# Sample-row scores of a differential attention laid out in four strips of keys on 128 partitions, and their softmax joined per head

## The chip, the cores and the metric

The kernel runs on all 8 cores of one Trainium2 chip, one launch, nothing exchanged between cores. The metric is the device time of the slowest core in microseconds.

## The reference, cut to what matters

One layer with two streams: 1024 prompt frames, and 32 sample frames that follow 128 cached ones. The part that the change touches is the differential attention: 4 heads, two maps each, keys and queries of 128 features.

```python
def diff_core(q, k, v, mask, lam):
    s = einsum('bqhmd,bkhmd->bhmqk', q, k) * DA_DK ** -0.5      # per head h, map m
    if mask is not None:
        s = where(mask, s, finfo(float32).min)
    p = softmax(s, axis=-1)
    a = p[:, :, 0] - lam * p[:, :, 1]
    return einsum('bhqk,bkhe->bqhe', a, v)
# prompt: mask = key chunk <= query chunk (64 frames a chunk)
# sample: keys = 128 cached + 32 own, no mask
```

Everything is float32.

## The kernel before

Each core owns one block of 128 prompt rows and 4 of the 32 sample rows. Beside its 128 own rows it carries an extra tile of 34 rows: the 32 sample frames (its own four last) and the two prompt frames ahead of its block, which the convolution needs later. Of the 34, only the last 8 (columns 26 to 33) feed attention outputs. Queries lie as `q_t` [128 features, map, 162], with columns 0 to 33 the extra tile and 34 to 161 the own block. Keys lie as `k_t` [128, map, 1186]: 34 extra, 128 own, 896 of the seven other blocks, 128 cached.

The score stage comes after retention. It runs over 4 heads of 2 maps (n = 0 to 7), and twelve gate projections (`gate(i)`, 32 products of 136 columns each, all but the last in one PSUM bank) are put between its steps by hand, so that TensorE has work while VectorE and ScalarE do the softmax. The order on TensorE for head h is: `scores(2h)`, a gate, for h above 0 `turn_weights` of head h-1 rounds 0 and 1, a gate, rounds 2 and 3, then `scores(2h+1)`, a gate. After the last head one more gate, then `weighed(0)`, the turning of head 3 in two parts about `weighed(1)`, and the other weighed sums.

`scores(n)` (L786) makes the own rows' scores as two products of 512 columns, and the extra rows' scores as two of 512 and one of 34 columns, with 128 query columns stationary, of which 34 rows of the result are read. A float32 product is two instructions on TensorE, a transpose one.

On VectorE, per map: mask added to the own scores (L1537), row maximum (L1539), the same for the extra rows (L1541, L1543) over 34 partitions by 1058 columns. ScalarE then takes the exponentials with the negated maximum as bias and sums them (L1221 own, L1224 extra), in the order gate copy, `softmax(2h)`, gate copy, `softmax(2h+1)`. When both maps of a head are there, VectorE divides and subtracts (L1548 to L1552), first the own rows, then the extra rows, each raising `a_done`.

`turn_weights` (L801) turns the weights by TensorE transposes, 17 a head in four rounds over two PSUM banks: 8 of the own rows (L813, L815) and 9 of the extra rows (L819 to L823). ScalarE copies each round out rounded (L1198 to L1204) and VectorE subtracts that to get the low part (L1513, L1516). The queues of VectorE and ScalarE are in order: an instruction that waits holds all behind it.

Of the kernel before, what the change touches and what calls it, by code (L numbers as in the profile page):

```python
# [86 lines left out]
def group_steps(pair):  # L87
# [9 lines left out]
    if pair < 2:  # L97
# [37 lines left out]
ROUNDS = [[("past", 0), ("past", 1), ("past", 2)], [("past", 3), ("past", 4), ("past", 5)],  # L135
          [("past", 6), ("own", 0), ("cache", 0)], [("e", 0)]]

LOW_ROUNDS = 3
# [17 lines left out]

CST, _at = {}, 0
for _n, _w in (("g_mix", 8), ("g_ffn", 8), ("g_ple", 8), ("g_dn", 2), ("lam", 4), ("dec_past", NB * HEADS), ("gq", P), ("gk", P),
               ("cos", TILES * 64), ("sin", TILES * 64), ("ident", P), ("conv_w", 3 * 2 * FT), ("conv_b", 2 * FT),
               ("conv_init", 8 * FT), ("flag", 1), ("kd_own", HEADS), ("kd_halo", HEADS), ("kd_run", HEADS),  # L160
               ("qd", HEADS * Q), ("d_own", HEADS * P), ("d_e", HEADS * Q), ("mask_own", KT * P), ("mask_e", KEYS - P)):
    CST[_n] = (_at, _w)
    _at += _w
# [17 lines left out]
def kernel_program(nc, t):  # L181
    with ExitStack() as ctx:
# [67 lines left out]
        e_e = sb("e_e", [E, 2, KEYS - P])  # L250
# [75 lines left out]
        def bc(v, n):  # L326
# [6 lines left out]
            o_ssq o_rt or_done st_done st_new s_st sc_own sc_e sm_own sm_e mx_own mx_e ex_own ex_e a_done at_done at_ev  # L333
# [238 lines left out]
        def _(pe):  # L572
# [212 lines left out]
            def scores(n):  # L785
# [5 lines left out]
                if n:  # L791
                    pe.wait_ge(S["sm_e"], n)
                else:
# [5 lines left out]
            def turn_weights(h, rounds):  # L799

                pe.wait_ge(S["a_done"], 2 * h + 2)  # L801
                if h == HEADS - 1 and 0 in rounds:
                    pe.wait_ge(S["gate_ev"], 12)
                for r in rounds:
                    n = 4 * h + r
                    if n >= 2:
                        before, r_before = divmod(n - 2, 4)
                        pe.wait_ge(S["at_ev"], n - 1)
                        pe.wait_ge(S["al_done"], LOW_ROUNDS * before + min(r_before + 1, LOW_ROUNDS))
                    for j, (kind, b) in enumerate(ROUNDS[r]):  # L810
                        out = ps[:, 5 + n % 2, j * QW:(j + 1) * QW]
                        if kind == "past":
                            pe.transpose(out[:, E:QW], e_own[:, map_slot(h, 0), (b + 1) * P:(b + 2) * P], ident)  # L813
                        elif kind == "own":
                            pe.transpose(out[:, E:QW], e_own[:, map_slot(h, 0), 0:P], ident)  # L815
                    for j, (kind, b) in enumerate(ROUNDS[r]):
                        out = ps[:, 5 + n % 2, j * QW:(j + 1) * QW]
                        if kind == "past":
                            last = pe.transpose(out[:, 0:E], e_e[:, map_slot(h, 0), b * P:(b + 1) * P], ident[0:E, 0:E])  # L819
                        elif kind == "cache":  # L820
                            last = pe.transpose(out[:, 0:E], e_e[:, map_slot(h, 0), NB * P:NB * P + PAST], ident[0:E, 0:E])
                        elif kind == "e":
                            last = pe.transpose(out[0:E, 0:E], e_e[:, map_slot(h, 0), NB * P + PAST:KEYS - P], ident[0:E, 0:E])  # L823
                    last.then_inc(S["at_done"], 1)

            def weighed(n):
# [7 lines left out]
                for b in range(KT):  # L834
                    if n == 2 and b in (0, 3, 6):
                        pe.wait_ge(S["at_ev"], 4 * HEADS - 3 + b // 3)
                        pe.wait_ge(S["al_done"], LOW_ROUNDS * (HEADS - 1) + 1 + b // 3)
# [6 lines left out]
                if n == 2:  # L844
                    pe.wait_ge(S["at_ev"], 4 * HEADS)
# [6 lines left out]
            def gate(i):  # L852

                if i == 11:
                    pe.wait_ge(S["at_ev"], 4 * HEADS - 5)
                    pe.wait_ge(S["al_done"], LOW_ROUNDS * (HEADS - 1))
# [20 lines left out]
            turn_weights(HEADS - 1, (0, 1))  # L877
            weighed(1)
            turn_weights(HEADS - 1, (2, 3))
# [88 lines left out]
        def _(act):  # L968
# [220 lines left out]
            def weights_out(h, rounds):  # L1189
                for r in rounds:  # L1190
                    n = 4 * h + r
# [3 lines left out]
                    for j, (kind, b) in enumerate(ROUNDS[r]):  # L1195
                        src = ps[:, 5 + n % 2, j * QW:(j + 1) * QW]
                        if kind == "past":
                            last = act.activation(a_t[:, b, h, :], src[:, Q0:QW], ACT.Copy, scale=inv[:, b:b + 1])  # L1198
                        elif kind == "own":
                            last = act.activation(a_t[:, OWN, h, 8:Q], src[:, E:QW], ACT.Copy, scale=inv[:, OWN:OWN + 1])  # L1200
                        elif kind == "cache":
                            last = act.activation(a_c[:, h, :], src[:, Q0:E], ACT.Copy)
                        else:
                            last = act.activation(a_e[0:E, h, :], src[0:E, Q0:E], ACT.Copy, scale=inv[0:E, ET:TILES])  # L1204
                    last.then_inc(S["at_ev"], 1)

# [11 lines left out]
            def softmax(n):  # L1218
# [5 lines left out]
                act.activation(e_e[:, slot, :], e_e[:, slot, :], ACT.Exp, bias=st[0:E, 82 + m:83 + m],  # L1224
                               accum_out=st[0:E, 88 + m:89 + m]).then_inc(S["ex_e"], 1)
# [7 lines left out]
            for h in range(HEADS):  # L1233
                gate_out(next(filled))
                if h:
                    weights_out(h - 1, (0, 1))
                    gate_out(next(filled))
                    weights_out(h - 1, (2, 3))
# [6 lines left out]
            gate_out(next(filled))  # L1245
            ax_out(0)
            weights_out(HEADS - 1, (0, 1))
            weights_out(HEADS - 1, (2, 3))
# [64 lines left out]
        def _(dve):  # L1313
# [191 lines left out]
            def weights_low(h, rounds):  # L1505

                for r in rounds:
                    n = 4 * h + r
                    dve.wait_ge(S["at_ev"], n + 1)
                    for j, (kind, b) in enumerate(ROUNDS[r]):  # L1510
                        src = ps[:, 5 + n % 2, j * QW:(j + 1) * QW]
                        if kind == "past":
                            last = dve.scalar_tensor_tensor(a_lo(h)[:, b, :], src[:, Q0:QW], inv[:, b:b + 1],  # L1513
# [309 lines left out]
```

## Time and profile before

| | us |
|---|---|
| median of 2 runs (654.17 to 655.54) | 654.86 |
| the profiled execution | 654.19 |
| its span on the slowest core (others 650.9 to 652.2) | 652.4 |
| score stage, 293.29 to 383.53 | 90.2 |
| of which first head / each of three more / tail | 14.8 / 20.8 / 13.1 |

The span runs from the first to the last instruction; 1.8 us of the execution's own time lie outside it. Rows name the engine, the line of the kernel, the operation, and output <- inputs. PE is TensorE's products, PEld its weight loads, DVE is VectorE, ACT ScalarE. The end of a product is modelled and overlaps the next, so the pace of products is read from starts. All products go through one helper line, L574; they are told apart by the names of their operands.

### The profile page before, as it was taken

To read this page: it belongs to the slowest core of one execution; us is meant where nothing else is said; L and a number is where in the kernel's file an instruction comes from. 1 tells how busy PE (TensorE), PEld (TensorE's weight loads), DVE (VectorE), ACT (ScalarE), POOL (GpSimd) and SP (SyncE) were. 2 spreads that over 40 slices of the span, in tenths; PEclk is the share of its full clock that TensorE was granted. 3 is DMA by queue.
4 is the path that set the end of the run, shared out by engine and by line. 5 is a ranking of instruction groups with operands and counts; after the bars stand their busy time and mean duration, and the time that the engine had idled before them with its cause. 6 is when DMAs were issued, how large, how long until landed. Compare 5 with 4: busy or idle time off the path is not lost.

```text
span 652.4 us, 11030 instructions; the slowest of 8 cores (650.9 to 652.4 us)
## 1 busy us (share of the span) xinstructions
PE 638.6 (98%) x4454; PEld 583.5 (89%) x4454; DVE 340.5 (52%) x671; ACT 232.4 (36%) x607; POOL 104.4 (16%) x155
## 2 busy tenths in 40 slices
PE   8999999999999999999999999999999999999997
PEld 7888887789778888997787899999999999999997
DVE  4878858975997221057887742203322465563103
ACT  2653437573765431123434545301000333231012
POOL 0585314522441000110000000000000100000000
PEclk9999999999999999999999999999999999999999
DMA  8736203320534303633534510033688788888893
GB/s 234 225 117 194 64 1 104 112 97 5 192 116 145 113 1 115 208 130 130 193 130 135 189 66 1 1 91 123 225 286 273 282 288 276 290 251 253 284 306 122
DMA packets 19442, 103.81 MB, mean 159 GB/s; under 512 B 2242, under 2 KB 2786, under 8 KB 12096
## 3 DMA queue, kind: packets, MB, share of 16 engines
q1 hardware_dynamic: 17856, 96.39, 44.8%
q0 software_dynamic: 1536, 6.73, 3.0%
q8 instruction: 35, 0.57, 0.3%
q14 instruction: 15, 0.12, 0.0%
HBM read 100.19 MB, written 2.92 MB: 158 GB/s over the span
## 4 chain that ended last, share of the span: by engine, by line
PE 82%; DVE 12%; ACT 3%; issue 2%; DMA 1%; ACTq 0%; DVEq 0%; POOLq 0%
PE ps L574 79%; DVE turned L1425 2%; DMA cst<-in_cst 1%; DVE rot L1424 1%; DVE z L1400 1%; ACT sq_z L1015 1%; PE ps L677 1%; ACT z L1024 1%; ACT w_hi L1084 1%; DVE dkp L1438 1%; DVE turned L1429 1%; DVE dkp L1437 1%; PE ps L813 1%; DVE dkp L1434 1%; DVE rot L1432 1%
## 5 line engine op out<-in xcount | busy, mean ns | idle before, releaser
L574 PE MATMUL ps<-ho,wbuf 128*128 128x136 f32 (+1 forms) x1024 | 131.2, 287 | 2.0 <-ACT fm L983 1.1
L574 PEld LDWEIGHTS ps<-ho,wbuf 128*128 128x128 f32 x1024 | 127.2, 189 | 2.6 <-issue 2.4
L574 PE MATMUL ps<-xn,wbuf 128*128 128x136 f32 x832 | 97.0, 279 | 0.0
L574 PEld LDWEIGHTS ps<-xn,wbuf 128*128 128x128 f32 x832 | 96.7, 190 | 0.0
L471 POOL TENSOR_TENSOR xs_lo<-xt,xs_hi 128x512 fp32r<-128x512 f32 x42 | 64.0, 1538 | 112.5 <-ACT xs_hi L1100 112.5
L574 PE MATMUL ps<-w_hi,xs_hi 128*128 128x512 f32 x168 | 68.0, 404 | 1.6 <-issue 1.6
L574 PE MATMUL ps<-w_hi,xs_lo 128*128 128x512 f32 x168 | 66.1, 393 | 0.0
L574 PE MATMUL ps<-w_lo_dk,xs_hi 128*128 128x512 f32 x112 | 44.1, 394 | 0.0
L574 PE MATMUL ps<-hid,wbuf 128*128 128x136 f32 x352 | 40.9, 279 | 0.0
L574 PEld LDWEIGHTS ps<-hid,wbuf 128*128 128x128 f32 x352 | 40.8, 190 | 0.0
L574 PEld LDWEIGHTS ps<-w_hi,xs_hi 128*128 128x128 f32 x168 | 31.6, 188 | 8.6 <-issue 1.8
L574 PEld LDWEIGHTS ps<-w_hi,xs_lo 128*128 128x128 f32 x168 | 31.5, 188 | 7.5
L574 PE MATMUL ps<-a_t,x_hi 128*128 128x272 f32 (+1 forms) x128 | 38.1, 298 | 0.0
L574 PE MATMUL ps<-a_t,x_lo 128*128 128x272 f32 (+1 forms) x128 | 36.7, 287 | 0.0
L574 PE MATMUL ps<-a_low,x_hi 128*128 128x272 f32 (+1 forms) x128 | 36.7, 287 | 0.0
L1294 ACT ACTIVATE cv<-u,cst 128x134 f32<-128x134 f32 x44 | 19.5, 491 | 46.2 <-DVE u L1616 46.2
L1015 ACT ACTIVATE sq_z<-ps,st 128x128 f32<-128x128 f32 x56 | 19.8, 366 | 30.8 <-PE ps L574 30.8
L574 PE MATMUL ps<-k_t,q_t 128*128 128x512 f32 (+1 forms) x80 | 30.4, 526 | 0.0
L1100 ACT ACTIVATE xs_hi<-xt 128x512 fp32r<-128x512 f32 x42 | 25.8, 633 | 11.0 <-PE ps L574 10.9
L574 PEld LDWEIGHTS ps<-k_t,q_t 128*128 128x128 f32 x80 | 14.5, 189 | 15.7 <-issue 15.4
L1624 DVE SCALAR_TENSOR_TENSOR cv<-u,cst,cv 128x134 f32<-128x134 f32 x88 | 27.3, 350 | 0.8
L1612 DVE TENSOR_TENSOR u<-ps,inv_b 128x272 f32<-128x272 f32 x22 | 9.7, 442 | 30.9 <-PE ps L574 30.8
(254 smaller groups left out, 1087.5 us busy)
## 6 DMA issues: line engine op xcount, KB each, us to landing
wbuf<-in_w SPq DMA_DIRECT2D x55, 1024.0 KB, 5.9
wbuf<-in_w SPq DMA_DIRECT2D x32, 512.0 KB, 5.6
wbuf<-in_w SPq DMA_DIRECT2D x16, 704.0 KB, 5.6
xt<-in_x_past SPq DMA_DIRECT2D x7, 512.0 KB, 7.9
x_rows<-in_x_rows SPq DMA_DIRECT2D x7, 512.0 KB, 4.0
cst<-in_cst POOLq DMA_DIRECT2D x1, 2023.5 KB, 10.3
x_rows<-in_x_rows SPq DMA_DIRECT2D x1, 1024.0 KB, 6.8
cst<-in_cst SPq DMA_DIRECT2D x1, 768.0 KB, 5.9
```

The costliest lines, as they stand in the source:

```text
L471: pool.tensor_tensor(lo[:, :, :], xt[:, tile, half * HALF:(half + 1) * HALF, :], hi[:, :, :].bitcast(F32), ALU.subtract).then_inc(S["xsl_d ...
L574: return pe.matmul(out, lhs, rhs, start=start, stop=stop)
L677: last = pe.transpose(ps[:, 3 + j % 2, m * P:m * P + r], src[0:r, m * P:(m + 1) * P], ident[0:r, 0:r])
L813: pe.transpose(out[:, E:QW], e_own[:, map_slot(h, 0), (b + 1) * P:(b + 2) * P], ident)
L1015: last = act.activation(sq_z[0:r, cut], src[:, cut], ACT.Square, scale=token_scale, accum_out=st[0:r, 64 + 4 * (j % 2) + m:65 + 4 * (j % 2 ...
L1024: last = act.activation(z[:, n % 2, cut], src[:, cut], ACT.Copy, scale=scal[:, tile * HEADS + h:tile * HEADS + h + 1])
L1084: act.activation(four(w_hi, k), w[:, k, :, :], ACT.Copy, scale=col("g_mix", k)).then_inc(S["wh_done"], 1)
L1100: act.activation(x_ring[j % X_RING][0][:, :, :], xt[:, tile, half * HALF:(half + 1) * HALF, :], ACT.Copy).then_inc(S["xsh_done"], 1)
L1294: act.activation(cv[:, g % 3, half, 2:Q], u[:, g % 3, half, 2:Q], ACT.Identity, bias=col("conv_b", j), scale=col("conv_w", 4 * FT + j)).th ...
L1425: out = dve.tensor_tensor(dst.rearrange("p (m n) -> p m n", m=4), src.rearrange("p (m n) -> p m n", m=4), bc(table[:, 0, :], 4), ALU.mult)
L1612: dve.tensor_tensor(u[:, g % 3, :, :], pair_bank(5 + g % 3), bc(inv_b[:, 0, 0:Q], 2), ALU.mult).then_inc(S["u_cp"], 1)
L1624: last = dve.scalar_tensor_tensor(v, u[:, g % 3, half, tap:Q - 2 + tap], col("conv_w", tap * 2 * FT + 2 * g + half), v, ALU.mult, ALU.add)
```

## The change

The extra rows' scores no longer lie as 34 rows by 1058 columns. A window of 32 query columns (2 to 33) is the stationary operand, and the 1024 keys of past and cache are split in four strips of 256; strip j goes to partitions 32j to 32j+31 of one PSUM bank, by a product whose output lies on those 32 partitions alone. The 34 extra keys are made by one product with 128 stationary columns ahead of them, and masked in all strips but the first. So the extra rows become 128 partitions by 290 columns in one bank, of which maps alternate between two. The exponentials take each strip's own maximum, so maxima and sums are joined per head by new steps: the negated maxima are turned into two rows (`maxima_in_rows`), the least over strips is taken and copied four times (`least_of_parts`), turned back (`least_in_columns`), the gap to it is exponentiated (`gap_to_least`, `parts_exp`), the sums are scaled (`share_of_parts`) and added over strips by a product with a 128 by 128 table of ones and zeros (`sums_of_parts`), and the weights formed (`e_weights`). The turning goes from 17 transposes in four rounds to 11 in three: 8 own in two rounds, and 3 of the extra rows in a third, whose results `e_weights_out` and `e_weights_low` spread over the blocks. The constants shrink by 640 columns. On-chip buffers keep their total size.

```diff
@@ scores(n), TensorE @@
-                if n:
-                    pe.wait_ge(S["sm_e"], n)
+                if n >= 2:
+                    pe.wait_ge(S["sm_e"], n - 1)
...
-                for b in range(2):
-                    mm(ps[:, 2 + b, :], q_t[:, n, 0:P], k_t[:, n, QW + 512 * b:QW + 512 * (b + 1)], True, True)
-                mm(ps[:, 4, 0:E], q_t[:, n, 0:P], k_t[:, n, 0:E], True, True).then_inc(S["sc_e"], 1)
+                window = q_t[:, n, WINDOW:WINDOW + 32]
+                mm(ps[:, 3 - n % 2, 2 * P:EW], q_t[:, n, WINDOW:WINDOW + P], k_t[:, n, 0:E], True, True)
+                for j in range(4):
+                    last = mm(ps[32 * j:32 * (j + 1), 3 - n % 2, 0:2 * P], window, k_t[:, n, QW + 2 * P * j:QW + 2 * P * (j + 1)], True, True)
+                last.then_inc(S["sc_e"], 1)
@@ new, TensorE @@
+            def turned_round_free(n):
+                if n >= 2:
+                    pe.wait_ge(S["at_ev"], n - 1)
+                    pe.wait_ge(S["al_done"], n - 1)
...
+            def turn_e(h):
+
+                n = TURN_ROUNDS * h + len(ROUNDS)
+                pe.wait_ge(S["ae_done"], h + 1)
+                turned_round_free(n)
+                for j in range(2):
+                    pe.transpose(ps[:, 5 + n % 2, j * P:(j + 1) * P], e_e[:, 2 * h % 4, j * P:(j + 1) * P], ident)
+                pe.transpose(ps[0:E, 5 + n % 2, 2 * P:3 * P], e_e[:, 2 * h % 4, 2 * P:EW], ident).then_inc(S["at_done"], 1)
+
+
+            def maxima_in_rows(h):
+                pe.wait_ge(S["mx_e"], 2 * h + 2)
+                if h:
+                    pe.wait_ge(S["summed_in"], h)
+                at_max = 100 + 2 * (h % 2)
+                pe.transpose(ps[0:2, 4, 0:P], st[:, at_max:at_max + 2], ident).then_inc(S["mt_done"], 1)
+
+            def least_in_columns(h):
+                pe.wait_ge(S["least_done"], h + 1)
+                pe.transpose(ps[:, 4, P:P + 2], least[0:2, :, :].rearrange("p j n -> p (j n)"), ident[0:2, 0:2]
+                             ).then_inc(S["least_out"], 1)
+
+            def sums_of_parts(h):
+                pe.wait_ge(S["share_done"], h + 1)
+                mm(ps[:, 4, P + 2:P + 4], c("fold"), st[:, 112:114], True, True).then_inc(S["summed"], 1)
@@ order on TensorE @@
                 scores(2 * h)
+                if h:
+                    least_in_columns(h - 1)
                 gate(next(filled))
                 if h:
-                    turn_weights(h - 1, (0, 1))
+                    turn_own(h - 1)
+                    sums_of_parts(h - 1)
                     gate(next(filled))
-                    turn_weights(h - 1, (2, 3))
+                    turn_e(h - 1)
                 scores(2 * h + 1)
                 gate(next(filled))
+                maxima_in_rows(h)
             gate(next(filled))
+            least_in_columns(HEADS - 1)
...
             weighed(0)
-            turn_weights(HEADS - 1, (0, 1))
-            weighed(1)
-            turn_weights(HEADS - 1, (2, 3))
+            turn_own(HEADS - 1)
+            sums_of_parts(HEADS - 1)
+            weighed(1, lambda: turn_e(HEADS - 1))
@@ new, VectorE @@
+            def least_of_parts(h):
+                dve.wait_ge(S["mt_done"], h + 1)
+                e(dve.tensor_reduce(least[0:2, 0, :], ps[0:2, 4, 0:P].rearrange("p (j n) -> p n j", j=4), axis=AX_X, op=ALU.min))
+                dve.tensor_copy(least[0:2, 1:4, :], bc(least[0:2, 0, :], 3)).then_inc(S["least_done"], 1)
...
+            def e_weights(h):
+                dve.wait_ge(S["summed"], h + 1)
+                e(dve.reciprocal(st[:, 116:118], ps[:, 4, P + 2:P + 4]))
+                e(dve.tensor_tensor(st[:, 116:118], st[:, 116:118], st[:, 114:116], ALU.mult))
+                e(dve.tensor_tensor(st[:, 117:118], st[:, 117:118], neg_lam, ALU.mult))
+                first, second = e_e[:, 2 * h % 4, :], e_e[:, (2 * h + 1) % 4, :]
+                e(dve.tensor_scalar(second, second, st[:, 117:118], None, ALU.mult))
+                dve.scalar_tensor_tensor(first, first, st[:, 116:117], second, ALU.mult, ALU.add).then_inc(S["ae_done"], 1)
```

On VectorE the own rows' L1548 to L1552 now come first and alone, `least_of_parts(h)` right behind them; `gap_to_least(h-1)` stands behind the own maximum of map 2h, `share_of_parts(h-1)` behind its extra maximum, and `e_weights(h-1)`, the low parts and `e_weights_low(h-1)` ahead of map 2h+1. For head 3, `x_low(1)` stands between `least_of_parts` and `gap_to_least`. On ScalarE `parts_exp(h-1)` comes first in head h, ahead of its first gate copy. All own low parts now cover 128 columns instead of 136.

## Rows read from the trace of the kernel before

**Rows 1.** The page, parts 1 and 2: busy time by engine; TensorE's granted clock in 40 slices.

```profile
PE 638.6 (98%) x4454; PEld 583.5 (89%) x4454; DVE 340.5 (52%) x671; ACT 232.4 (36%) x607; POOL 104.4 (16%) x155
...
PEclk9999999999999999999999999999999999999999
```

**Rows 2.** Stretch, length, busy us (count) of PE, PEld, DVE, ACT, POOL; granted clock, DMA.

```profile
293.29:308.13 14.84, 14.84 (x86) 11.00 (x86) 12.40 (x12) 4.46 (x7) 1.12 (x2) 1.00 0.39 142
308.13:328.91 20.78, 20.78 (x135) 16.30 (x134) 16.49 (x24) 8.31 (x21) 0.00 (x0) 1.00 0.41 152
...
370.40:383.53 13.13, 12.48 (x105) 11.74 (x103) 8.71 (x16) 7.06 (x15) 0.00 (x0) 1.00 0.44 160
```

**Rows 3.** Timeline of TensorE, second head: start us, duration us, instruction, count.

```profile
308.13 3.74 PE L574 MATMUL ps<-k_t,q_t 128*128 128x512 f32 x10
311.71 3.95 PE L574 MATMUL ps<-ho,wbuf 128*128 128x136 f32 x32
315.50 0.49 PE L813 MATMUL ps<-cst,e_own 128*128 128x128 f32 x3
315.92 0.37 PE L819 MATMUL ps<-cst,e_e 34*128 34x34 f32 x3
...
317.00 3.97 PE L574 MATMUL ps<-ho,wbuf 128*128 128x136 f32 x32
320.81 0.27 PE L813 MATMUL ps<-cst,e_own 128*128 128x128 f32 x1
...
321.44 3.84 PE L574 MATMUL ps<-k_t,q_t 128*128 128x512 f32 x10
325.12 3.95 PE L574 MATMUL ps<-ho,wbuf 128*128 128x136 f32 x32
```

**Rows 4.** Timeline at the second head's start: ScalarE and VectorE.

```profile
308.33 0.40 ACT L1216 ACTIVATE gates<-ps 128x272 f32<-128x272 f32 x1 [3.25 <-PE ps L574]
...
309.88 0.17 DVE L1548 RECIPROCAL st<-st 128x2 f32<-128x2 f32 x1 [2.29 <-ACT e_own L1221]
310.08 0.16 DVE L1549 TENSOR_TENSOR st<-st 128x1 f32<-128x1 f32 x1
...
310.28 0.75 DVE L1551 TENSOR_SCALAR e_own<-e_own,st 128x1024 f32<-128x1024 f32 x1
...
311.07 1.28 DVE L1552 SCALAR_TENSOR_TENSOR e_own<-e_own,st 128x1024 f32<-128x1024 f32 x1
...
312.27 0.15 DVE L1548 RECIPROCAL st<-st 34x2 f32<-34x2 f32 x1
```

**Rows 5.** Timeline: a run of 256-column products, and one weight load between 512-column ones.

```profile
268.77 7.07 PE L574 MATMUL ps<-wbuf,u_t 128*128 128x256 f32 x32
...
303.34 0.19 PEld L574 LDWEIGHTS ps<-k_t,q_t 128*128 128x128 f32 x1 [0.24 <-issue]
```

**Rows 6.** Groups of the score stage by form: count, busy us, mean ns, idle before.

```profile
L1543 DVE TENSOR_REDUCE st<-e_e 34x1 f32<-34x1058 f32 x8 | 10.0, 1247 | 0.3
L1541 DVE TENSOR_TENSOR e_e<-ps,cst 34x1058 f32<-34x1058 f32 x8 | 9.9, 1242 | 0.0
...
L823 PEld LDWEIGHTS ps<-cst,e_e 34*34 34x34 f32 x4 | 0.4, 93 | 0.0
```

**Rows 7.** Timeline of the stage's tail, TensorE and VectorE.

```profile
374.09 0.38 PE L574 MATMUL ps<-a_t,x_hi 128*128 128x272 f32 x1
...
374.37 1.29 DVE L1552 SCALAR_TENSOR_TENSOR e_own<-e_own,st 128x1024 f32<-128x1024 f32 x1
...
378.11 0.55 PE L813 MATMUL ps<-cst,e_own 128*128 128x128 f32 x3 [0.65 <-DVE e_e L1552]
...
379.67 0.39 PE L574 MATMUL ps<-a_t,x_hi 128*128 128x272 f32 x1
...
379.94 1.69 DVE L1513 SCALAR_TENSOR_TENSOR a_low<-ps,st,a_t 128x136 fp32r<-128x136 f32 x6 [0.55 <-ACT a_t L1198]
...
383.53 0.39 PE L574 MATMUL ps<-a_t,x_hi 128*128 128x272 f32 x1
```

More of the change, by code:

```diff
@@ L154 @@
 PG_BANKS = (0, 1, 2, 4)
+EW = 2 * P + E
+WINDOW = Q0 - 24
 CST, _at = {}, 0
@@ L799, in turn_weights @@
[L799 to L823, printed above, removed]
-                    last.then_inc(S["at_done"], 1)
@@ new lines, in turn_own @@
+            def turn_own(h):
+                pe.wait_ge(S["a_done"], h + 1)
+                for r in range(len(ROUNDS)):
+                    n = TURN_ROUNDS * h + r
+                    turned_round_free(n)
+                    if (h, r) == (HEADS - 1, 1):
+                        pe.wait_ge(S["gate_ev"], 12)
+                    for j, b in enumerate(ROUNDS[r]):
+                        at_key = 0 if b == OWN else (b + 1) * P
+                        last = pe.transpose(ps[:, 5 + n % 2, j * P:(j + 1) * P], e_own[:, map_slot(h, 0), at_key:at_key + P], ident)
+                    last.then_inc(S["at_done"], 1)
@@ L1186, in _, with weights_out @@
                     o_root(h - 1)
-            def weights_out(h, rounds):
-                for r in rounds:
-                    n = 4 * h + r
+            def weights_out(h):
+                for r in range(len(ROUNDS)):
+                    n = TURN_ROUNDS * h + r
                     act.wait_ge(S["at_done"], n + 1)
@@ L1194, in weights_out, with e_weights_out, parts_exp @@
                         act.wait_ge(S["s_st"], 32)
[L1195 to L1204, printed above, removed]
-                    last.then_inc(S["at_ev"], 1)
+                    for j, b in enumerate(ROUNDS[r]):
+                        last = act.activation(a_t[:, b, h, 8:Q], ps[:, 5 + n % 2, j * P:(j + 1) * P], ACT.Copy, scale=inv[:, b:b + 1])
+                    last.then_inc(S["at_ev"], 1)
+            def e_weights_out(h):
+                n = TURN_ROUNDS * h + len(ROUNDS)
+                act.wait_ge(S["at_done"], n + 1)
+                act.activation(a_c[:, h, :], ps[:, 5 + n % 2, 2 * P - 8:2 * P], ACT.Copy)
+                act.activation(a_e[0:E, h, :], ps[0:E, 5 + n % 2, 2 * P + 24:2 * P + 32], ACT.Copy, scale=inv[0:E, ET:TILES]
+                               ).then_inc(S["at_ev"], 1)
+            def parts_exp(h):
+                act.wait_ge(S["gap_done"], h + 1)
+                act.activation(st[:, 114:116], st[:, 114:116], ACT.Exp).then_inc(S["summed_in"], 1)
             def x_high(f):
@@ new lines, in e_weights_low @@
+            def e_weights_low(h):
+                n = TURN_ROUNDS * h + len(ROUNDS)
+                dve.wait_ge(S["at_ev"], n + 1)
+                for j in range(2):
+                    count = 4 - j
+                    src = ps[:, 5 + n % 2, j * P:j * P + 32 * count].rearrange("p (t q) -> p t q", q=32)[:, :, 24:32]
+                    part = part_t[:, j:j + 2 * count - 1:2, :]
+                    last = dve.tensor_tensor(part, src, inv[:, j:j + 2 * count - 1:2].unsqueeze(2).broadcast_to([P, count, 8]), ALU.mult)
+                e(last)
+                e(dve.tensor_copy(a_t[:, 0:NB, h, 0:8], part_t[:, :, :]))
+                dve.tensor_tensor(a_lo(h)[:, 0:NB, 0:8], part_t[:, :, :], a_t[:, 0:NB, h, 0:8].bitcast(F32), ALU.subtract
+                                  ).then_inc(S["al_done"], 1)
@@ L1554, in _ @@
-            x_low(1)
-            weights_low(HEADS - 1, range(LOW_ROUNDS))
+                dve.wait_ge(S["ex_own"], 2 * h + 2)
+                e(dve.reciprocal(st[:, 92:94], st[:, 84:86]))
+                e(dve.tensor_tensor(st[:, 93:94], st[:, 93:94], neg_lam, ALU.mult))
+                first, second = e_own[:, map_slot(h, 0), :], e_own[:, map_slot(h, 1), :]
+                e(dve.tensor_scalar(second, second, st[:, 93:94], None, ALU.mult))
+                dve.scalar_tensor_tensor(first, first, st[:, 92:93], second, ALU.mult, ALU.add).then_inc(S["a_done"], 1)
@@ L1556, in _ @@
+                least_of_parts(h)
+            x_low(1)
+            gap_to_least(HEADS - 1)
+            share_of_parts(HEADS - 1)
+            e_weights(HEADS - 1)
+            weights_low(HEADS - 1)
+            e_weights_low(HEADS - 1)
             for f in range(2, KT):
@@ L1706, in shape_tables @@
     out["mask_own"] = own
-    e = np.zeros((P, KEYS - P))
-    past, cached = slice(0, NB * P), slice(NB * P, NB * P + PAST)
-    e[0:NS, past], e[0:NS, NB * P + PAST + NS:] = MASKED, MASKED
-    e[NS:E, past], e[NS:E, cached.start:] = hidden, MASKED
-    out["mask_e"] = e
+    keys = np.concatenate([hidden, np.full(PAST, MASKED)])
+    e = np.full((4, 32, EW), MASKED)
+    for j in range(4):
+        e[j, 30:, 0:2 * P] = keys[2 * P * j:2 * P * (j + 1)]
+    e[3, 0:30, P:2 * P] = 0.0
+    e[0, 0:30, 2 * P:2 * P + NS] = 0.0
+    out["mask_e"] = e.reshape(P, EW)
+    out["fold"] = np.tile(np.eye(32), (4, 4))
     out["flag"] = np.full((P, 1), 1.0 if core else 0.0)
```

99 lines of the change are left out of this document (54 added, 45 removed).

## The prediction

> **What bounds the kernel now.** I read the page's busy times first. TensorE is busy for 98% of the span and its clock is granted in full in every slice, while VectorE has 52% and ScalarE 36% [rows 1]. So what counts is time on TensorE, or a new hole in it. Then I cut the score stage into its stretches. The first head has 14.84 us and TensorE busy for all of it; a later head has 20.78 us, all of it busy, with VectorE at 16.49; only the tail has a hole, 13.13 against 12.48 [rows 2]. VectorE's work on the extra rows is therefore hidden already, and making it cheaper gives nothing by itself. Third I read TensorE's order in one later head [rows 3]. Starts give what each step holds of the engine: `scores` 308.13 to 311.71 is 3.58; a gate 311.71 to 315.50 is 3.79; rounds 0 and 1 of the turning 315.50 to 317.00 are 1.50; a gate 3.81; rounds 2 and 3 320.81 to 321.44 are 0.63; the odd map's scores 321.44 to 325.12 are 3.68 (0.10 of it the change from narrow transposes back); a gate 3.79. The sum is 20.78, the stretch.
>
> **Term 1, the scores.** Eight instructions of 512 columns and two of 34 take 3.58. The 512-column starts are 0.43 apart (the weight load in between is 0.19 long, after 0.24 idle [rows 5]), so eight are 3.44 and the small two 0.14. The own part, 4 x 0.43 = 1.72, and the small two stay. What changes are four 512-column instructions, 1.72, into four strips of two 256-column instructions. A 256-column instruction takes 7.07/32 = 0.22 [rows 5]. No row shows products on separate groups of 32 columns, so I bound: one behind another they are 8 x 0.22 = 1.76, no gain; all four side by side, only the two instructions of one product in series, 2 x 0.22 = 0.44. I take a value between: products start in order, the second instruction of a strip must follow its first on the same columns, and only the next strip's first can run beside it. That makes 5 slots, 1.10. A change of array shape is read from the turning: own transposes are (0.49 - 0.27)/2 = 0.11 apart, the last at 315.72, and the first narrow one starts at 315.92 [rows 3], 0.09 late. Into strips and back is 0.18. So scores take 1.72 + 0.14 + 1.10 + 0.18 = 3.14 in place of 3.58: -0.44 (bounds +0.22 and -1.10).
>
> The Trainium skill, "TensorEngine Tiling (Array Packing)", Key Properties, says that tiles of the array are independent and that changing the tiling mode drains the engine. The second half agrees with the 0.09 above; by the first half taken whole, scores would take 2.48, a rival below.
>
> **Term 2, the turning.** Twelve plus five transposes, 1.50 + 0.63 = 2.13, become 8 own (8 x 0.115 = 0.92), the product of `sums_of_parts` (two instructions behind their weight loads, 2 x 0.11 = 0.22) and three transposes with one change of shape (0.35 + 0.10 = 0.45): 1.59, so -0.54 a head. The extra transposes were the cheap ones, so six fewer give little.
>
> **Term 3, the new wait, which takes the gain.** `least_in_columns(h-1)` stands on TensorE right behind `scores(2h)` and ahead of the gate. Count from G, the end of the head's last gate (308.13). ScalarE copies that gate at 308.33, because the copy is ahead of the odd map's softmax in its queue, and only then exponentiates; VectorE has been idle for 2.29 when the own sums reach it at 309.88, and its own-row division ends so that the next instruction starts at 312.27 [rows 4]. That is G + 4.14, and nothing in it depends on the extra rows' size: VectorE waits there for ScalarE, not for itself. Behind it come the reduce over 128 elements and the copy. Small VectorE instructions take 0.16 and 0.04 between dependent ones [rows 4]; a column adds (1242 - 160)/1058 = 1.0 ns [rows 6]. So 0.29 + 0.04 + 0.26 = 0.59, and the result is there at G + 4.73. TensorE hears of it 0.05 later and needs some 0.2 for the transpose and two changes of shape: the gate starts at G + 4.99, whatever the scores take, where before it started at G + 3.58. TensorE would arrive at G + 0.28 (`maxima_in_rows`, one transpose and a change of shape) + 3.14 = 3.42 and stand until 4.78, 1.36 us. Behind the waiting instruction stands the gate, whose copy and everything after shift alike. The cost is +1.41 for three heads. Even strips in series (arrival at 4.08) do not change it.
>
> Are the other new waits covered? From G + 4.99 the gate ends at 8.78. VectorE does the own mask and maximum of map 2h from 4.73 to 7.2, then the gap; ScalarE's `parts_exp` has nothing waiting behind it until the gate copy at 9.0; the extra mask and maximum now take 0.45 each (0.16 + 290 x 1.0 ns, instead of 1.24 and 1.25 [rows 6]), the share is there by 8.5. `sums_of_parts` comes at 9.7: covered by 1.2. `e_weights` runs from 10.0 for 1.4 us (three small ones, 0.35 and 0.46 for 290 columns, scaled from 0.75 and 1.28 for 1024 [rows 4]) and `turn_e` comes at 13.7: covered. So a later head is +1.41 - 0.54 - 0.44 = +0.43, and three are +1.3. The first head has no joining: 2 x -0.44 = -0.9.
>
> **Term 4, the tail.** Here VectorE's own division starts its last instruction at 374.37, so it is free at 375.57, and the least of parts is out at 376.1; `least_in_columns(3)` ends at 376.4, where `weighed(0)` started at 374.09 [rows 7]: +2.3. `weighed(0)` takes 378.11 - 0.65 - 374.09 = 3.37, so 379.8. `turn_own` and `sums_of_parts`, 1.14, end at 380.95; the old wait of 0.65 is gone. Then `turn_e`, in the middle of `weighed(1)`, comes at 382.55, but its bank needs the low parts of the first round, which stand on VectorE behind `e_weights`: 381.0 + 1.4 = 382.4, plus four at 0.27 (0.28 from 1.69/6 [rows 7]), 383.5. TensorE stands for 1.0. With 0.45 for the transposes and 1.7 for the second half, `weighed(2)` starts at 385.7 where it started at 383.53 [rows 7]; the last low parts are out at 385.5, just under that. +2.2. If the second wait were not there, +1.2.
>
> The constants' smaller load and the shorter exponentials cost nothing and give nothing: transfers and ScalarE both wait for TensorE here.
>
> **Sum.** -0.9 + 1.3 + 2.2 = +2.6. The profiled execution took 654.19, so 656.8; the median of the runs is 0.67 above that execution, so 657.5.
>
> **The rivals.**
> Strips in series. For it: this trace has only full-width products, in order. Then each of five score steps (those not swallowed by the wait) costs 0.66 more: +3.3, in all +5.9, 660.8. A worse form of it: strips in series and the weight loads no longer under the products. For 34 columns a load is 0.093 [rows 6]; 8 x 0.093 x 5 = 3.7 more, 664.5. This ends slower than before; it would pass 2% (13.1 us) only if a strip instruction took 13.1 - 5.9 = 7.2 over 40, 0.18 us more, about a full-width load of 0.19 [rows 5] each time in the open. Against it: the load of 0.19 lies inside a pace of 0.43 here [rows 5].
>
> All strips side by side. The two instructions of one product do not hold up the next strip. Five steps x -0.66 = -3.3: in all -0.7, 654.2. Against it: products go in order, and each is two instructions on the same columns. The Trainium skill, "TensorEngine Tiling (Array Packing)", Theoretical Speedup, speaks for it, with up to fourfold for 32 columns.
>
> The wait at the head's start does not bind, because VectorE gets its sums earlier. Then the head's start costs 0.28 + 3.14 + 0.2 = 3.62 for 3.58, and the tail about +0.6: -0.9 + 3 x (0.04 - 0.54 - 0.44) + 0.6 = -3.1, 651.8. Against it: the 2.29 of idle ahead of 309.88 [rows 4] says VectorE waits for ScalarE, which waits for the gate.
>
> TensorE's clock falls in the new holes. It stays full through the holes that are there [rows 1]; the new ones are 1.4 to 2 us. Small, and what it would cost no row shows.
>
> **Chances.** Partly side by side, as summed: 0.46. In series 0.22, with open loads 0.06. All side by side 0.15. Wait not binding 0.07. Something else, a clock or a stall on every joining step, beyond 2% slower 0.03, faster by over 2% 0.01. The range takes in the series case and the fully parallel one with some error of the small steps, and leaves out the open loads and part of the case without a wait: 652.5 to 662. All cases named lie within 2% (about 13 us, what a measurement of this kernel can tell from no change), so: faster 0.01, the same 0.96, slower 0.03.
>
> **What would show it.** Term 1: the start of the own products to the next step in the first head, 3.14. In series the strips' starts are 0.22 apart; partly parallel they come in pairs, close together; fully, all within 0.44. Term 3: TensorE idle some 1.4 before the transpose of `least`, three times, released by VectorE's copy, and G to gate near 5.0; later heads 21.2 long. Term 4: a hole near 1.9 before `weighed(0)` and 1.0 inside `weighed(1)`. VectorE's busy time falls by some 10 us, with no effect. The forecast is wrong if own sums reach VectorE earlier than 1.75 after the gate, or if small transposes cost much more than 0.2.

## The result, and the profile after

| | before | after |
|---|---|---|
| median, us | 654.69 (35 runs) | 656.24 (36 runs) |
| ratio, 95% interval | | 1.0019 (1.0012 to 1.0026) |
| profiled execution / span of its slowest core | 654.19 / 652.4 | 656.76 / 655.0 |
| spans of the eight cores | 650.9 to 652.4 | 650.0 to 655.0 |
| granted clock of the cores | 0.999 to 1.000 | 0.990 to 1.000 |
| score stage of the slowest core | 90.2 | 93.05 (292.71 to 385.76) |

The change made the kernel slower by 0.19%, some 1.2 us; 2.6 was forecast. In some executions of either kernel two or more cores show a clock of 0.81 to 0.96 and take some per cent longer, so where spans or times of single executions are given below, they are those of the other, undisturbed cores (clock over 0.98), or of executions that have only such cores.

The small total hides two larger effects. First the page's busy times and granted clock, against [rows 1]:

```profile
PE 633.5 (97%) x4478; PEld 584.1 (89%) x4478; DVE 328.6 (50%) x707; ACT 228.3 (35%) x611; POOL 104.0 (16%) x155
...
PEclk9999999999999999999889999999999999999999
```

TensorE is busy for 5.1 us less by this count and the span is longer; in two slices, both of the score stage, the clock is below nine tenths. The second head on the slowest core, TensorE alone (start, duration, instruction, count), against [rows 3]:

```profile
305.49 0.27 PE L840 MATMUL ps<-cst,st 128*2 128x128 f32 x1
305.60 2.60 PE L579 MATMUL ps<-k_t,q_t 128*128 128x512 f32 x14
310.23 0.22 PE L844 MATMUL ps<-cst,least 2*128 2x2 f32 x1 [2.04 <-DVE least L1571]
310.38 5.64 PE L579 MATMUL ps<-ho,wbuf 128*128 128x136 f32 x32
315.86 1.04 PE L822 MATMUL ps<-cst,e_own 128*128 128x128 f32 x8
...
316.88 3.96 PE L579 MATMUL ps<-ho,wbuf 128*128 128x136 f32 x32
320.67 0.38 PE L831 MATMUL ps<-cst,e_e 128*128 128x128 f32 x2
...
321.00 2.59 PE L579 MATMUL ps<-k_t,q_t 128*128 128x512 f32 x14
323.52 3.97 PE L579 MATMUL ps<-ho,wbuf 128*128 128x136 f32 x32
327.33 0.27 PE L840 MATMUL ps<-cst,st 128*2 128x128 f32 x1
```

The odd map's scores now take 2.52 (321.00 to 323.52), where the narrow transposes ahead of them made them 3.68 before and those of the even map took 3.58. The transpose of the least values waits 2.04, and the gate starts 4.89 behind the end of the last one. That gate then lasts 310.38 to 315.86, 5.48, where the next takes 3.79: it is the same work. The chain behind the wait, VectorE's rows there, against [rows 4]:

```profile
307.25 0.17 DVE L1625 RECIPROCAL st<-st 128x2 f32<-128x2 f32 x1 [2.84 <-ACT e_own L1256]
...
308.43 1.28 DVE L1629 SCALAR_TENSOR_TENSOR e_own<-e_own,st 128x1024 f32<-128x1024 f32 x1
309.63 0.27 DVE L1570 TENSOR_REDUCE least<-ps 2x32 f32<-2x128 f32 x1
309.94 0.24 DVE L1571 COPY least<-least 2x96 f32<-2x96 f32 x1
```

The own sums reach VectorE 1.76 after G = 305.49 and the least values are out at G + 4.69, as forecast (1.75 and 4.73). Now the stretches of the same execution on core 5, the slowest, with the columns of [rows 2]: the four heads and the tail.

```profile
292.71:305.49 12.78, 12.78 (x94) 9.92 (x93) 9.24 (x12) 3.83 (x7) 1.12 (x2) 1.00 0.44 165
305.49:327.33 21.84, 19.80 (x141) 16.84 (x139) 13.52 (x33) 7.15 (x22) 0.00 (x0) 0.92 0.42 145
327.33:349.04 21.71, 19.67 (x141) 16.71 (x139) 13.52 (x33) 7.15 (x22) 0.00 (x0) 0.92 0.42 146
349.04:369.22 20.18, 18.14 (x142) 15.18 (x139) 13.53 (x33) 7.15 (x22) 0.00 (x0) 1.00 0.45 157
369.22:385.76 16.54, 13.69 (x102) 13.23 (x99) 9.45 (x27) 7.43 (x20) 0.00 (x0) 0.90 0.40 128
```

The granted clock (third figure from the end) is 0.92 in the second and third heads and 0.90 in the tail. For one stretch the cores can be laid side by side: the wait and the gate behind it, on core 5 and then on core 7.

```profile
305.49:315.86 10.37, 8.33 (x50) 6.83 (x48) 6.10 (x12) 2.25 (x6) 0.00 (x0) 0.84 0.29 101
```

```profile
305.49:315.86 10.37, 8.34 (x65) 6.80 (x64) 6.41 (x14) 3.54 (x11) 0.00 (x0) 1.00 0.34 112
```

0.84 against 1.00. Inside that gate of core 5 the clock is at half, the lower of its two levels (1.2 and not 2.4 GHz), and it is full again in the turning behind it:

```profile
312.00:313.00 1.00, 1.00 (x7) 1.00 (x6) 1.00 (x3) 0.20 (x1) 0.00 (x0) 0.50 0.00 0
315.86:316.88 1.02, 1.02 (x13) 1.02 (x11) 0.00 (x0) 0.78 (x3) 0.00 (x0) 1.00 0.00 0
```

Core 7 kept its clock in the whole stage: its second head is 20.17 long (305.62 to 325.79) with a wait of 2.03. A time in which TensorE stands is called a hole below, and a drop of its clock to the lower level behind one, a fall. A fall costs 21.84 - 20.18 = 1.66 here, and which core falls behind which hole differs. The chip's time is that of the slowest core, so in the main that of the core with most falls. The two holes of the tail:

```profile
374.92 0.22 PE L844 MATMUL ps<-cst,least 2*128 2x2 f32 x1 [1.72 <-DVE least L1571]
...
383.79 0.41 PE L831 MATMUL ps<-cst,e_e 128*128 128x128 f32 x2 [1.13 <-DVE a_low L1549]
```

### The profile page after: what moved, and what is told of

It reads as the page before. It is cut to its first block, busy times and chain, and to the rows that moved or that the text cites. A ratio compares the mean times of both kernels' runs of the same rounds, so it can differ in the third digit from the quotient of the medians.

```text
span 655.0 us, 11115 instructions; the slowest of 8 cores (650.0 to 655.0 us)
## 1 busy us (share of the span) xinstructions
PE 633.5 (97%) x4478; PEld 584.1 (89%) x4478; DVE 328.6 (50%) x707; ACT 228.3 (35%) x611; POOL 104.0 (16%) x155
## 4 chain that ended last, share of the span: by engine, by line
PE 80%; DVE 13%; ACT 4%; issue 2%; DMA 1%; ACTq 0%; DVEq 0%
PE ps L579 78%; DVE turned L1463 2%; DVE rot L1462 1%; DVE z L1438 1%; ACT sq_z L1045 1%; PE ps L682 1%; DMA xo<-in_x_e 1%; DVE e_own L1629 1%; ACT z L1054 1%; ACT w_hi L1114 1%; DVE dkp L1476 1%; DVE turned L1467 1%; DVE dkp L1475 1%; DVE dkp L1472 1%; DVE rot L1470 1%
## 5 line engine op out<-in xcount | busy, mean ns | idle before, releaser
L579 PE MATMUL ps<-ho,wbuf 128*128 128x136 f32 (+1 forms) x1024 | 134.4, 291 | 1.1 <-ACT fm L1013 1.1
L579 PEld LDWEIGHTS ps<-ho,wbuf 128*128 128x128 f32 x1024 | 130.3, 193 | 3.6 <-issue 3.5
L1598 DVE TENSOR_TENSOR x_lo<-x_rows,x_hi 128x1024 fp32r<-128x1024 f32 x8 | 9.8, 1224 | 30.6 <-ACT x_hi L1247 30.6
L579 PEld LDWEIGHTS ps<-w_lo_dk,xs_hi 128*128 128x128 f32 x112 | 21.1, 188 | 4.3
```

What stands on the lines that cost most here:

```text
L579: return pe.matmul(out, lhs, rhs, start=start, stop=stop)
L1598: dve.tensor_tensor(x_lo[f % 2][:, :, :], x_rows[:, 0:KT, f * P:(f + 1) * P], x_hi[f % 2][:, :, :].bitcast(F32), ALU.subtract).then_inc(S[ ...
```

## The experiments

The runs below were made in three sessions, each on another chip and each with the kernel before beside them. The table has the median span of the undisturbed cores, their mean clock, and the median span of those among them whose clock was full (1.000).

| kernel | undisturbed cores | median span | mean clock | span at full clock |
|---|---|---|---|---|
| before, sessions 1 / 2 / 3 | 52 / 124 / 34 | 651.8 / 651.4 / 651.2 | 0.9992 / 0.9992 / 0.9995 | 651.6 / 651.3 / 651.2 |
| after (first measurement) | 292 | 651.8 | 0.9953 | 649.4 |
| again (session 2) | 82 | 651.7 | 0.9954 | 649.7 |
| strips_alone (1) | 36 | 646.6 | 0.9989 | 647.0 |
| small_e (1) | 46 | 650.6 | 0.9993 | 650.5 |
| one_strip (1) | 50 | 657.0 | 0.9977 | 656.4 |
| filled (1) | 44 | 649.9 | 0.9992 | 649.7 |
| half_filled (3) | 26 | 649.6 | 0.9990 | 649.6 |
| before_hole (2) | 42 | 663.1 | 0.9951 | 660.3 |
| moved (2) | 52 | 644.8 | 0.9982 | 643.8 |
| moved_tail (2) | 32 | 642.2 | 0.9994 | 642.2 |
| moved_one_strip (3) | 24 | 652.6 | 0.9995 | 652.5 |

The kernel before is not free of falls either: 18 of its 210 cores are at 0.997 or less, against 230 of the 292 of the changed kernel.

**strips_alone: the strips without the joining.** The kernel before with

```diff
-  for b in range(2):
-      mm(ps[:, 2 + b, :], q_t[:, n, 0:P], k_t[:, n, QW + 512 * b:...], True, True)
...    # the product of the 34 extra keys stays, and now comes first
+  for j in range(4):
+      mm(ps[32*j:32*(j+1), 3 - n % 2, 0:2*P], q_t[:, n, 2:34], k_t[:, n, QW + 2*P*j:...], True, True)
```

> The kernel before, with only the extra rows' products changed to four strips of 32 query columns on the four groups of partitions; mask, softmax and turning are as before and read the old places, so the extra rows' weights mean nothing. Theory A (strips run side by side, the clock falls only behind holes on TensorE): a score step is 2.52 us in place of 3.58 in all eight maps, -8.5; the turning then comes at G + 6.3 and waits some 0.3 for the extra rows' division in three heads, so about -7.4 and a time near 647.3, with the granted clock at 1.00 on all cores. Theory B (the lowered clock of the changed kernel comes from the strips, which use the array in another way): the same step lengths, but a clock of 0.99 on most cores and a time near 651.

The spans are 5.2 shorter (651.8 to 646.6), not 7.4, and the clock is that of the kernel before (0.9989 against 0.9992): the strips do not lower it. Score steps are 2.52. The missing 2.2 turned into waits in three heads, 1.0 a head where 0.3 was expected, two of them in these rows of TensorE's timeline:

```profile
312.66 0.55 PE L814 MATMUL ps<-cst,e_own 128*128 128x128 f32 x3 [0.18 <-DVE e_e L1553]
...
318.38 0.30 PE L814 MATMUL ps<-cst,e_own 128*128 128x128 f32 x1 [0.18 <-DVE a_low L1514]
...
319.18 0.19 PE L824 MATMUL ps<-cst,e_e 34*34 34x34 f32 x1
```

0.18 is what the profile counts before each; by starts, the transposes come 0.35 late (a gate from 308.50 ends at 312.31), 0.36 late (318.38) and the last (319.18) 0.3 late, 1.0 a head. What the last one waits for, the rows don't name. The division of the extra rows and the low parts, which had less cover than the 1.06 by which each score step shrank, come out from under TensorE's shorter path. A shorter step on the bounding engine uses up the cover of all that ran beside it.

**small_e: VectorE's lighter work without the strips.** The kernel before, with `width = 290 if h else 1058` on L1541, L1543, L1224, L1551 and L1552.

> The kernel before, with the extra rows' mask, maximum, exponential and division cut to the first 290 columns for heads 1 to 3; columns beyond keep the values of head 0, so the weights mean nothing. It has the smaller VectorE and ScalarE work of the change and nothing else of it. Theory A (that work was hidden): only the tail's wait of 0.65 us goes, 654.1, no difference to be told. Rival (VectorE's load holds TensorE up somewhere, so that the lighter work is part of the gain): 2 us or more below before, under 652.7.

650.6 against 651.8 in the session (651.4 and 651.2 in the others): about 1 us less. TensorE's timeline shows no wait left in the stage, so the tail's 0.65 is gone. On core 5 the stage up to the start of `weighed(1)` takes 85.41, where the slowest core of the kernel before took 86.38 (293.29 to 379.67), 0.97 less; 0.82 of that lies between the starts of `weighed(0)` and `weighed(1)`. In the heads VectorE's load was hidden. Theory A holds but for a few tenths, and the rival's 2 us are not there. The end of `weighed(0)` and the turning behind it, on core 4, now without a wait:

```profile
375.85 0.29 PE L574 MATMUL ps<-a_e,x_rows 128*128 128x16 f32 x2
375.99 0.53 PE L813 MATMUL ps<-cst,e_own 128*128 128x128 f32 x3
```

**one_strip: the same products on the same 32 columns of the array.** The changed kernel with

```diff
-  last = mm(ps[32 * j:32 * (j + 1), 3 - n % 2, 0:2 * P], window, ...)
+  last = mm(ps[0:32, 3 - n % 2, 0:2 * P], window, ...)
```

> The changed kernel with all four strips' products written to the first 32 partitions, so that they use the same columns of the array one behind another; three quarters of the extra rows' scores are stale. Theory A (side by side before, clock falls only behind long holes): a score step grows from 2.52 to about 3.8 us, +6.5 in the five steps that no wait swallows; the wait at the head's start shrinks from 2.04 to about 0.75 and the clock no longer falls there, -3.5 on the slowest core: about 659. Theory B (clock falls because of strips): the clock stays as low as in the changed kernel and the time is near 663. If the array did not run strips side by side in the changed kernel, the steps stay 2.52 and the time 656.

Groups by form of the stage, TensorE's busy time for the 64 strip instructions, first of the changed kernel, then of this one:

```profile
L579 PE MATMUL ps<-k_t,q_t 128*32 128x256 f32 x64 | 5.1, 391 | 0.0
```

```profile
L579 PE MATMUL ps<-k_t,q_t 128*32 128x256 f32 x64 | 15.3, 382 | 0.0
```

5.1 against 15.3 us for the same instructions. A score step is 3.80 against 2.52, 1.28 more, and the prediction's terms fit both: 3.80 = 1.72 + 0.14 + 0.18 + 8 x 0.22 for strips one behind another, and 2.52 = 1.72 + 0.14 + 0.18 + 0.48, about two slots of 0.22, for the changed kernel. So all four strips run together there. The timeline of its second head:

```profile
307.53 0.27 PE L840 MATMUL ps<-cst,st 128*2 128x128 f32 x1
...
312.27 0.22 PE L844 MATMUL ps<-cst,least 2*128 2x2 f32 x1 [0.75 <-DVE least L1571]
312.42 3.98 PE L579 MATMUL ps<-ho,wbuf 128*128 128x136 f32 x32
316.23 1.04 PE L822 MATMUL ps<-cst,e_own 128*128 128x128 f32 x8
```

The wait is 0.75 (it was 2.04) and the gate starts 4.89 behind 307.53 as in the changed kernel: on this step the strips' whole gain is swallowed. In the profiled execution no core's clock fell behind the 0.75 holes; five of the eight read 0.90 in the tail, where 1.7 and 1.1 remain. At full clock the spans are 7.0 over the changed kernel's (656.4 to 649.4; 6.5 expected), and two undisturbed executions took 660.4 and 662.0 (659 expected).

**filled: the wait kept, but TensorE busy in it.** Ahead of each of the four transposes of least values:

```diff
...    # two waits, until the last head's use of the bank is over
+  for _ in range(4):
+      mm(ps[:, 5, 0:256], q_t[:, 0, 0:P], q_t[:, 1:3, 0:P], True, True)   # read by nobody; bank 6 behind the last head
   least_in_columns(h - 1)
```

> The changed kernel with four products of 256 columns (eight instructions, 1.76 us) that nobody reads put on TensorE ahead of each of the four waits of the transpose of the least values, so the waits are covered by work and nothing ends sooner. Theory A (the clock falls behind the holes): holes of 0.3 us at most, clock 1.00 on all cores in the score stage, and the slowest core comes down to the span of a core whose clock did not fall in the changed kernel (649 to 650, plus the 1.8 outside): 651.5. Theory B (the clock falls because of strips, or the clock has nothing to do with it): 656.2 as the changed kernel.

```profile
305.96 0.27 PE L840 MATMUL ps<-cst,st 128*2 128x128 f32 x1
...
308.60 1.99 PE L579 MATMUL ps<-q_t 128*128 128x256 f32 x8
310.71 0.22 PE L844 MATMUL ps<-cst,least 2*128 2x2 f32 x1
310.86 3.97 PE L579 MATMUL ps<-ho,wbuf 128*128 128x136 f32 x32
314.67 1.04 PE L822 MATMUL ps<-cst,e_own 128*128 128x128 f32 x8
```

The transpose starts at G + 4.75 (G = 305.96; the changed kernel has 4.74), the gate behind it takes 3.81 in place of 5.48, and the mean clock is 0.9992, that of the kernel before. The tail's second hole, 1.1, is still there in all eight cores, and the clock stays full behind it. Work that nobody reads made the kernel faster: the median core takes 649.9 in place of 651.7 or 651.8 (measured in other sessions), and four undisturbed executions took 652.8 to 655.1, above the 651.5 expected; the changed kernel's took 654.3 to 657.4. So the clock is lost in the holes: with the strips kept and the holes filled it is back.

**half_filled: holes of about one microsecond.** The same with two products.

> As the kernel with filled waits, but two products (0.88 us) instead of four ahead of each wait of the transpose of the least values, so three holes of about 1.16 us and one of 0.85 are left, and nothing else moves. Theory A1 (how often the clock falls grows with the hole): the mean clock of undisturbed cores between 0.9954 (holes of 2.04) and 0.9992 (filled), time between 651.5 and 656.2, near 653.5. Theory A2 (short holes do nothing): clock and time as with all filled, 0.999 and about 653, since holes of 0.75 were seen with no fall.

```profile
309.06 0.22 PE L844 MATMUL ps<-cst,least 2*128 2x2 f32 x1 [0.98 <-DVE least L1579]
```

The holes are 0.98 in the heads and 0.85 in the tail, and the mean clock is 0.9990, the median span 649.6: as filled (A2), not between (A1). Two undisturbed executions took 652.4 and 653.7, which fits either theory; the clock decides. In the profiled execution no core's clock fell in the stage: 32 of these holes and eight of 1.1 passed at full clock.

**before_hole: a hole in the kernel before, without any strip.**

```diff
   scores(2 * h)
+  if h:
+      pe.wait_ge(S["a_done"], 2 * h)
   gate(next(filled))
```

> The kernel before, no strips in it, with one wait added: ahead of the first gate of heads 1 to 3 TensorE waits until both divisions of the last head are done. It makes a hole of about 3.1 us (G + 3.58 to G + 6.65) in each of three heads. Theory A (the clock falls behind a hole, with or without strips): each head is 3.1 longer, +9.2, and on most cores the clock falls behind some of the holes, 1.65 each, so the slowest core is 3 to 5 more: 667 to 669, mean clock 0.99 to 0.995. Theory B (the strips lower the clock): +9.2 alone, 664, and the clock as in the kernel before.

TensorE's new waits in the stage: whom it waited for, us in total, times, longest.

```profile
PE ps L574 <- DVE e_e L1554: 8.8, 3, 2.9
```

Three holes of 2.9. At full clock the span grows by 9.0 (651.3 to 660.3), the holes themselves; but only 3 of 42 cores kept the full clock, the mean is 0.9951 and the median span 663.1. The ratio is 1.0184 (1.0155 to 1.0214), 665.4 to 668.3 in the undisturbed executions, where 667 to 669 was expected by A. B's 664 and full clock are out: a hole lowers the clock without any strip.

**again: the changed kernel once more.**

> The changed kernel once more, unaltered, beside the others on this chip. Theory A: four holes of 2.04, 2.04, 2.04 and 1.72 us before the transpose of the least values, and a granted clock below full on most cores, mean near 0.995; slowest core 656.2, a core with a full clock 649.4. If clock falls were a matter of the chip and not of the kernel, the mean clock here would be as the kernel before has it on the same chip.

```profile
PE ps L844 <- DVE least L1571: 7.8, 4, 2.0
PE ps L831 <- DVE a_low L1549: 1.1, 1, 1.1
```

656.45, ratio 1.0011 (0.9998 to 1.0025), mean clock 0.9954 beside 0.9992 of the kernel before on the same chip: the lowered clock belongs to the kernel.

**moved: the transpose of the least values inside the gate.**

```diff
# TensorE, heads 1 to 3
   scores(2 * h)
-  least_in_columns(h - 1)
-  gate(next(filled))
+  gate(next(filled), lambda: least_in_columns(h - 1))    # called behind 24 of its 32 products
# VectorE, map 2h
   mask added to the own scores
+  gap_to_least(h - 1)
   own maximum
-  gap_to_least(h - 1)
+  share_of_parts(h - 1)
   mask and maximum of the extra rows
-  share_of_parts(h - 1)
```

> The changed kernel with the transpose of the least values put three quarters into the next gate instead of ahead of it, for heads 1 to 3, and on VectorE the gap ahead of the own rows' maximum and the share right behind it, so that the sums are there when TensorE reaches them. Theory A: no hole is left in the heads, a later head is 0.1 + 2.52 + 3.96 + 1.04 + 3.79 + 0.33 + 2.52 + 3.81 = 18.1 us in place of 20.2 at full clock, 6.2 less over three, and the clock falls of the heads go too; the tail keeps its holes of 1.7 and 1.1 and at most one fall. Near 656.2 - 6.2 - 3 = 647. Rival (the joining is a chain that TensorE waits for wherever it is put): the holes come back before the sums or the extra transposes, and the time stays over 651.

647.5 to 648.3 in undisturbed executions; ratio to before 0.9893 (0.9874 to 0.9913). In the stage only the tail's waits are left:

```profile
PE ps L846 <- DVE least L1571: 1.7, 1, 1.7
PE ps L833 <- DVE a_low L1549: 1.1, 1, 1.1
```

The joining is no chain that TensorE must wait for. It had been asked for too early. The moves on TensorE and on VectorE were made together, and no run tells what each alone is worth.

**moved_tail: the tail too.** As moved, and `least_in_columns(3)` halfway into `weighed(0)`, `turn_e(3)` behind six of the eight blocks of `weighed(1)` in place of four.

> As the one before, and in the tail the last transpose of least values put into the first weighed sum, and the extra rows' transposes three quarters into the second one. Theory A: both tail holes (1.72 and 1.13) shrink to some 0.2 each with perhaps 0.7 of new wait ahead of the third weighed sum, 1.5 to 2 less again, and no clock fall: near 645. Rival (the tail waits for the division whatever the order): the same time as the one before.

645.0, ratio 0.9847 (0.9832 to 0.9863): the fastest of all. Its second head, and all waits of TensorE in the stage:

```profile
305.76 0.27 PE L842 MATMUL ps<-cst,st 128*2 128x128 f32 x1
305.87 2.60 PE L579 MATMUL ps<-k_t,q_t 128*128 128x512 f32 x14
308.40 3.05 PE L579 MATMUL ps<-ho,wbuf 128*128 128x136 f32 x24
311.37 0.22 PE L846 MATMUL ps<-cst,least 2*128 2x2 f32 x1
311.52 1.20 PE L579 MATMUL ps<-ho,wbuf 128*128 128x136 f32 x8
...
324.02 0.27 PE L842 MATMUL ps<-cst,st 128*2 128x128 f32 x1
```

```profile
PE ps L579 <- DVE a_low L1563: 0.5, 1, 0.5
PE ps L833 <- DVE a_low L1548: 0.4, 1, 0.4
PE ps L846 <- DVE least L1570: 0.2, 1, 0.2
```

A head is 324.02 - 305.76 = 18.26 (18.1 expected), nothing waits in it, and the tail's holes are 0.5, 0.4 and 0.2. The mean clock is 0.9994.

**moved_one_strip: what the strips are worth when nothing swallows them.** moved_tail with the one line of one_strip.

> The kernel that beat both, moved_tail, with the four strips' products all on the first 32 columns of the array and partitions, one behind another; three quarters of the extra rows' scores are stale. Theory A (with the wait gone every score step is on the path): 8 x 1.28 = +10.2, so 645.0 + 10.2 = 655.2. Rival (something else, VectorE's chain, holds the moved kernel up by now, and part of the strips' gain is slack): +7 or less, under 652.

At full clock 652.5 against 642.2, +10.3 (10.2 expected): all eight steps count. No execution of it had only undisturbed cores, so the spans stand in for the 655.2. That the strips run side by side and not one behind another is worth 10.3 us in moved_tail, and 7.0 in the kernel as changed.

## Why the prediction was right or wrong

**The total** was forecast at 2.6 over before and came out at 1.2 (ratio) to 1.5 (medians). It is on the right side of zero and inside the range, but the forecast is about twice the change, and that it came so near is luck. At full clock the changed kernel is 2.0 us faster, not 2.6 slower: 3.1 of that difference is the scores, the other 1.5 are small steps taken too dear. The lowered clock, for which I had put down nothing, then cost some 3.5 of the measured median.

**Term 1, the scores: the step that was mis-sized.** I took "5 slots, 1.10" for the strips, on the ground that the second instruction of a product holds up the next strip's first. The runs showed two slots: 0.48, a step of 2.52, -1.06 in place of -0.44 for each map. The first head, where nothing is joined, shows it clean: 12.78 against 14.84, -2.06 against my -0.9. It was the rival "all strips side by side", to which I gave 0.15. one_strip shows that it is the separate columns that do it. The Trainium skill's "TensorEngine Tiling (Array Packing)", Key Properties, has it so: tiles work in parallel. The trace agrees, with 5.1 against 15.3 us for the same 64 instructions. Over the five steps that no wait swallows this is 3.1 more gain than summed.

**Term 2, the turning**, -0.54 a head: eight own transposes and the product of sums take 315.86 to 316.88, 1.02 (1.14 forecast), the three others 0.33 (0.45). Right, slightly too dear.

**Term 3, the new wait.** Its place, its cause and its end were right: gate at G + 4.89 (4.99), three times, released by VectorE's copy, and independent of the strips' speed, since one_strip gives 4.89 as well. Because scores were shorter than summed the hole was 2.04 and not 1.36. The claim that VectorE waits for ScalarE there held; small_e shows that its lighter load was worth 0.97 in the stage, 0.82 of it in the tail.

**Term 4, the tail**, +2.2: +1.9 on core 7 at full clock (366.14 to 381.18, 15.04, against 13.13), with holes of 1.72 (1.8) and 1.13 (1.0). Right.

At full clock these make -2.1 + 3 x -0.6 + 1.9 = -2.0; the spans say 649.4 against 651.2 to 651.6.

**The clock: the step that was missing.** "TensorE's clock falls in the new holes. Small, and what it would cost no row shows" stood among the rivals with no price and no more than a share of 0.03. It is what made the kernel slower. Three falls on the slowest core of the profiled execution, 1.66, 1.53 (21.71 against 20.18) and 1.5 (16.54 against 15.04), are 4.7: -2.0 + 4.7 = 2.7, near the 2.6 between the spans 655.0 and 652.4. That this is also the 2.6 of the forecast is chance, for no term of it has the clock. I argued that the clock "stays full through the holes that are there", but the longest hole there between the warm-up and the last microseconds is this one of 1.60, once, and the next is 1.07:

```profile
67.23 0.47 PE L574 MATMUL ps<-w_hi,xs_hi 128*128 128x512 f32 x1 [1.60 <-issue]
```

One hole that the clock survived in one execution could not speak for four of up to 2 us. It doesn't always survive that one either: of the 96 cores in the twelve traces two fell there, behind 1.64 (filled, core 3) and 2.57 (small_e, core 0). I set no price where the half clock gave an upper bound. With holes on all cores, the chip's time goes with the core with most falls: in undisturbed executions of the changed kernel the slowest core's span has a median of 654.5, 5.1 over the 649.4 of full clock and so about three falls of the four possible, while the median core of all, 651.8, has between one and two.

Cover arguments: "covered by 1.2" for the sums and the cover of `turn_e` in the heads held; no such wait appears there. What I did not see is the plain consequence: with so much cover the transpose could move, and moved_tail is 1.5% faster than before.

## What to carry to other kernels

When a shorter step ends in front of a wait whose end is set by another engine, its gain is lost there in full, and worse: the freed time is a hole on TensorE. Here a hole of 1.7 to 2.0 us was followed by a lowered clock on a third to a half of the cores, at some 1.6 us each time, and with four such holes most cores met it at least once. Put each small step of a cross-engine exchange behind work that TensorE has anyway, as late as its own consumer allows, before judging whether the layout pays: with the same strips the kernel was 0.2% slower than before in one order and 1.5% faster in the other. For a program on all cores, price a random penalty by the core that draws it most often.

## What the runs showed of the hardware that was not expected

Products on four separate groups of 32 columns ran all together although each float32 product is two instructions: 64 instructions of 256 columns in 5.1 us of TensorE's time, 15.3 on one group.

Filling each hole with eight useless instructions made the median core 1.8 us faster (649.9 against 651.7), because the clock stayed up. Behind which holes it fell, counted over the eight cores of each trace:

| length of the hole, us | traces | holes | followed by a fall |
|---|---|---|---|
| 0.75 to 1.1, score stage | after, again, filled, half_filled, moved, one_strip | 104 | 0 |
| 1.6 at 66 us, up to 2.6 on single cores | all twelve | 96 | 2 |
| 1.7, tail | after, again, moved, one_strip | 32 | 16 |
| 2.0, heads | after, again | 48 | 17 |
| 2.9, heads | before_hole | 24 | 8 |

So between 1.7 and 2.9 the share of falls did not grow with the length. Why the holes of 1.6 at 66 us almost never cost the clock, and those of 1.7 in the tail half the time, no run here shows. Which core fell behind the same 2.04 us hole differed within one execution: seven of eight in the second head, three in the third, none in the fourth. In the gate behind such a hole the clock was at the lower of its two levels, 1.2 in place of 2.4 GHz, for part of the gate (0.84 on average over 10.4 us). The Trainium skill, "TensorE: Matmul & The Clock Gate", Part 1, describes such a gate with these two levels; the granted 0.50 and 1.00 in the rows of core 5 agree.
